# A raw-weight projection stage with six places for adaLN weights, its mixer steps placed anew over 24 chunks, and the recurrence in four pairs

**Profile.** The page is one execution under the profiler, slowest core; times in us unless marked ns, Lnnn a source line. Parts: engine busy times, 40 slices in busy tenths (PEclk is TensorE's granted clock), DMA queues, the critical chain, the costliest instruction groups (busy, mean ns, idle before and its releaser), DMA issues.

```text
span 2439.1 us, 35552 instructions
## 1 busy us (share of the span) xinstructions
PE 2323.8 (95%) x12570; PEld 1980.5 (81%) x12570; DVE 1778.3 (73%) x2217; ACT 951.4 (39%) x1101; POOL 203.3 (8%) x177
## 2 busy tenths in 40 slices
PE   5998988989999999999989999998999999999998
PEld 3667777778888888888878888787888888888887
DVE  6735377998887888778896665688887666666667
ACT  2011135344433443344455455434443334433443
POOL 0000001510000000000240000042000000000014
PEclk9999899999999999999999999999999999999999
DMA  9976577867777777777766666665776555555554
GB/s 372 422 279 258 205 299 277 321 234 285 278 284 279 284 284 268 285 279 288 276 223 263 255 246 233 243 227 225 289 285 245 186 187 187 186 188 188 189 204 156
DMA packets 86616, 619.79 MB, mean 254 GB/s; under 512 B 10264, under 2 KB 10520, under 8 KB 11544
## 3 DMA queue, kind: packets, MB, share of 16 engines
q1 hardware_dynamic: 85680, 617.79, 66.9%
q10 hardware_dynamic: 872, 1.15, 0.1%
HBM read 616.80 MB, written 2.10 MB: 254 GB/s over the span
## 4 chain that ended last, share of the span: by engine, by line
PE 78%; DVE 11%; DMA 7%; issue 3%; ACT 2%; SPq 0%; DVEq 0%; POOL 0%; POOLq 0%; ACTq 0%
PE ps L1032 45%; PE ps L1030 11%; PE ps L1035 11%; DMA adaw<-ada_dram 7%; DVE adaw L609 4%; PE ps L969 3%; DVE wlow L601 3%; PE ps L982 2%; ACT whigh L423 1%; DVE work L726 1%; PE ps L946 1%; DVE hn L732 1%; PE ps L993 1%; DVE work L639 0%; PE ps L999 0%
## 5 line engine op out<-in xcount | busy, mean ns | idle before, releaser
L423 ACT ACTIVATE whigh<-raw 128x1024 fp32r<-128x1024 f32 x704 | 744.7, 1061 | 1102.3 <-PE ps L1032 1062.1
L601 DVE TENSOR_TENSOR wlow<-raw,whigh 128x1024 fp32r<-128x1024 f32 x704 | 878.7, 1266 | 365.0 <-ACT whigh L423 354.7
L1032 PE MATMUL ps<-hn,whigh 128*128 128x512 f32 x3232 | 1018.3, 396 | 1.7 <-DVE wlow L601 1.7
L1032 PE MATMUL ps<-mid,whigh 128*128 128x512 f32 x1856 | 588.9, 397 | 10.6 <-DVE wlow L601 10.6
L1032 PEld LDWEIGHTS ps<-hn,whigh 128*128 128x128 f32 x3232 | 493.2, 189 | 2.7 <-issue 2.6
L609 DVE CUSTOM_DVE_ANT_0 adaw<-adaw,cact 128x2048 f32<-128x2048 f32 x176 | 406.2, 2309 | 115.2 <-DMA adaw<-ada_dram 115.1
L1030 PE MATMUL ps<-hn,wlow 128*128 128x256 f32 x1616 | 449.7, 278 | 0.0
L1035 PE MATMUL ps<-hn,wlow 128*128 128x256 f32 x1616 | 448.1, 277 | 0.0
L1030 PEld LDWEIGHTS ps<-hn,wlow 128*128 128x128 f32 x1616 | 303.4, 188 | 73.9
L1035 PEld LDWEIGHTS ps<-hn,wlow 128*128 128x128 f32 x1616 | 303.8, 188 | 69.2
L1032 PEld LDWEIGHTS ps<-mid,whigh 128*128 128x128 f32 x1856 | 285.3, 189 | 15.1 <-issue 9.8
(11 more groups left out here) (215 smaller groups left out, 1450.4 us busy)
## 6 DMA issues: line engine op xcount, KB each, us to landing
raw<-wts_dram SPq DMA_DIRECT2D x386, 1024.0 KB, 4.8
adaw<-ada_dram SPq DMA_DIRECT2D x176, 1024.0 KB, 6.7
raw<-ada_dram SPq DMA_DIRECT2D x16, 1024.0 KB, 12.5
work<-wts_dram SPq DMA_DIRECT2D x6, 1024.0 KB, 11.5
x<-xT_dram SPq DMA_DIRECT2D x4, 512.0 KB, 11.4
out_dram<-x SPq DMA_DIRECT2D x4, 512.0 KB, 2.6
cact<-c_row_dram SPq DMA_DIRECT2D x1, 1024.0 KB, 5.3
work<-lru_w_dram ACTq DMA_DIRECT2D x1, 1024.0 KB, 4.8
```

What stands on the lines that cost most here:

```text
L423: act.activation(whigh[:, (2 * s + h) % 4, :], raw[:, s, h * HALF:(h + 1) * HALF], ACT.Copy)\
L601: dve.tensor_tensor(wlow[:, half, :], raw[:, s, h * HALF:(h + 1) * HALF], whigh[:, half, :].bitcast(F32), ALU.subtract).then_inc(S["low_re ...
L1032: ins = pe.matmul(ps[:, s, :], whigh[:, half, w], src[:, kk, :, :], start=kk == 0, stop=kk == kts - 1, skip_group_check=True)
```

**Old kernel.**

| what | value |
|---|---|
| median of 3 runs | 2442.7 us (2438.53 to 2443.05) |
| the profiled execution, its span | 2440.77 us, 2439.1 us |
| TensorE matmul busy | 2323.8 us (95%) |
| VectorE busy | 1778.3 us (73%) |
| ScalarE busy | 951.4 us (39%) |
| mean DMA rate | 254 GB/s |
| DMA rate of the first two fortieths (the prologue) | 372 and 422 GB/s |
| raw-weight stage, first to last of its matmuls | 145.5 to 387.1 us |
| first matmul of `out0` | 395.3 us |

**Task.**

```python
c_act = jax.nn.silu(c)
shift, scale, gate = jnp.split(c_act @ ada_w[layer, 0] + ada_b[layer, 0], 3, axis=-1)
hn = rmsnorm(x, norm_g[layer, 0]) * (1.0 + scale) + shift

# mixer of layer 0
proj = h @ w_in                                    # 2048 -> 5128
xa, ya, q, k, v, o, ig, fg = jnp.split(proj, cuts, axis=-1)
xa = causal_depthwise_conv(xa, conv_w, conv_b)     # width 4
out_a = rglru(xa, gate_w, gate_b, lam) * gelu(ya)  # r, i = sigmoid(block-diagonal gates of xa)
                                                   # a = exp(8 r log_sigmoid(lam)); u = sqrt(1 - a^2) i xa
                                                   # state_t = a_t state_{t-1} + u_t
hb = mlstm_chunkwise(q, k, v, ig + mgb[0], fg + mgb[1])   # 4 heads
out_b = norm(hb) * sigmoid(o)
mix = jnp.concatenate([out_a, out_b], axis=-1) @ w_out
x = x + gate * mix                                 # then SwiGLU, then layer 1 (attention, SwiGLU)
```

**Patch.** The 24 chunks become numbered slots. Tables say how many units each slot takes and which mixer steps each engine runs in it, before or after the eviction of the chunk. The units get six places: the two of `adaw`, and four more in the memory of `whigh` and `wlow`, which hold nothing before `out0`; a load may run up to six units ahead. `XC` (convolution and recurrence) and the gate weights `GW` move out of `work` into the unused half of `hn`, so the recurrence no longer waits for the mLSTM output to leave `XC` and `QK`. Tanh of `o`, the first convolution tap and GeLU are done in the chunk's eviction instead of a separate pass. The recurrence runs in four pairs on PSUM banks 6 and 7 instead of two groups of four on banks 4 to 7. The number of bytes, units and matmuls stays.

```diff
+FULL_UNITS = (1, 2, 1, 2, 2, 2, 1, 2, 1, 2, 1, 2, 1, 1, 1, 1, 1, 1, 2, 1, 2, 2, 1, 1)
+FULL_PE = {0: [("gate_sums", None)], 1: [("gate_rows", None)], 3: [("head", 0)], 5: [("head", 1)], 7: [("head", 2)], 9: [("head", 3)],
+           11: [("head", 4)], 12: [("lru", 0)], 13: [("head_roots", None)], 14: [("lru", 1)], 15: [("mlstm_out", None)],
+           16: [("lru", 2)], 18: [("lru", 3)]}
+FULL_ACT_FIRST = {11: [("head", 4)], 13: [("lru_roots", 0)], 15: [("lru_roots", 1)], 17: [("lru_roots", 2)], 18: [("lru_out", 0)],
+                  19: [("lru_roots", 3), ("lru_out", 1)], 20: [("lru_out", 2), ("lru_out", 3)], 21: [("lru_out", 4)],
+                  22: [("lru_out", 5)], 23: [("lru_out", 6)]}
+FULL_ACT = {1: [("gate_rows", None)], 3: [("head", 0)], 5: [("head", 1)], 7: [("head", 2)], 9: [("head", 3)], 12: [("lru", 0)],
+            13: [("head_roots", None)], 14: [("lru", 1)], 16: [("mlstm_low", None), ("lru", 2)], 18: [("lru", 3)],
+            23: [("lru_out", 7)]}
+FULL_DVE = {1: [("gate_sums", None)], 2: [("gate_rows", None)], 4: [("head", 0)], 6: [("head", 1)], 8: [("head", 2)],
+            9: [("conv", 0)], 10: [("head", 3), ("conv", 1)], 11: [("conv", 2)], 12: [("head", 4), ("conv", 3)],
+            13: [("lru", 0), ("conv", 4), ("gated", None)], 14: [("head_roots", None), ("lru_end", 0), ("conv", 5)],
+            15: [("lru", 1), ("conv", 6)], 16: [("mlstm_out", None), ("lru_end", 1), ("conv", 7)],
+            17: [("mlstm_low", None), ("lru", 2)], 18: [("lru_end", 2), ("lru_out", 0)], 19: [("lru", 3), ("lru_out", 1)],
+            20: [("lru_end", 3), ("lru_out", 2), ("lru_out", 3)], 21: [("lru_out", 4)], 22: [("lru_out", 5)],
+            23: [("lru_out", 6)], 24: [("lru_out", 7)]}
+FULL_RING = 6
...
-    body(IN0, "o", 0, 0, 16, 6, inner={0: ("gate_sums", None), 1: ("gate_rows", None), 3: ("head", 0)})
-    body(IN0 + 1, "o", 0, 1, 19, 6, inner={1: ("head", 1), 3: ("head", 2)})
-    body(IN0 + 2, "x_branch", 0, 0, 22, 6, inner={0: ("head", 3), 2: ("head", 4), 3: ("head_roots", None)})
-    body(IN0 + 3, "x_branch", 0, 1, 25, 6, inner={1: ("mlstm_out", None), 3: ("conv", None)})
-    body(IN0 + 4, "y_branch", 0, 0, 28, 6, inner={1: ("lru", 0), 3: ("lru_out", 0)})
-    body(IN0 + 5, "y_branch", 0, 1, 31, 4, inner={0: ("lru", 1), 3: ("lru_out", 1)})
+    for j in range(6):
+        body(IN0 + j, FULL[j // 2], 0, j % 2, 0, 0)
...
+        with nc.sbuf_tensor("adaw_more", [P, FULL_RING - 2, D], F32) as adaw_more:
+            pass
         whigh = sb("whigh", [P, 4, HALF], F32R)
...
-        QK, XC, X, Y = (work[:, i:i + 8, :] for i in (0, 8, 16, 24))
-        GW = QK
+        O, X, Y = (work[:, i:i + 8, :] for i in (8, 16, 24))
+        GW, XC = lru_space[:, 0:8, :], lru_space[:, 8:16, :]
...
+            def load_unit(u):                                   # on SyncE
+                place, loaded, _ = full_place(u)
+                k = u - EARLY
+                if k < 2 or k >= 5 * FULL_RING + 2:
+                    sp.wait_ge(S["unit_done"], u - 2 + 3)
+                elif k >= FULL_RING:
+                    sp.wait_ge(S["unit_done"], u - FULL_RING + 3)
+                sp.dma_start(place, ada[u, :, :]).then_inc(loaded, 16)
+
+            def full_body(n):                                   # on SyncE
+                for s in range(CH):
+                    sp.wait_ge(S["halves_multiplied"], n * 8 + 2 * s + 2 + CREDIT)
+                    sp.dma_start(raw[:, s, :], wts[n * CH + s + CH + KT, :, :]).then_inc(weight_loaded[s], 16)
+                    for u in full_units(n * CH + s):
+                        ahead = u + FULL_RING
+                        if ahead < EARLY + 5 * FULL_RING + 2:
+                            load_unit(ahead)
...
+            def full_body(n, kind, i):                          # on ScalarE
+                for s in range(CH):
+                    m, slot = 4 * i + s, n * CH + s
+                    chunk = ps[:, s, 0:T]
+                    if splits_ahead(n, s, kind, 0):
+                        split(*split_lead(n, s))
+                    for stage in FULL_ACT_FIRST.get(slot, ()):
+                        between(*stage)
+                    act.wait_ge(S["halves_multiplied"], n * 8 + 2 * s + 2 + CREDIT)
+                    if kind == "o":
+                        act.activation(O[:, m, :], chunk, ACT.Tanh, scale=0.5).then_inc(S["chunks_evicted"], 1)
+                    elif kind == "x_branch":
+                        act.activation(X[:, m, :], chunk, ACT.Copy)
+                        act.activation(XC[:, m, :], chunk, ACT.Identity, scale=convw[:, m, 3:4], bias=convw[:, m, 4:5])\
+                           .then_inc(S["chunks_evicted"], 1)
+                    else:
+                        act.activation(Y[:, m, :], chunk, ACT.Gelu_apprx_tanh).then_inc(S["chunks_evicted"], 1)
+                    for stage in FULL_ACT.get(slot, ()):
+                        between(*stage)
...
+            def full_body(n, kind):                             # on VectorE
+                for s in range(CH):
+                    slot = n * CH + s
+                    if splits_ahead(n, s, kind, 0):
+                        split(*split_lead(n, s))
+                    unit(full_units(slot)[0])
+                    for stage in FULL_DVE.get(slot, ()):
+                        between(*stage)
+                    for u in full_units(slot)[1:]:
+                        unit(u)
```

More of the change, by code:

```diff
@@ L133, in run_stream @@
         b = g * 3 + (IN1 + 2)
[L134 to L137, removed]
+        body(b, "vs", 0, g, g * 3 + 74, 2, inner={1: [("scores", g)]})
+        body(b + 1, "q", 0, g + 1, g * 3 + 75, 2, inner={1: [("sums", g)]})
+        body(b + 2, "k", 0, g + 1, g * 3 + 76, 2, inner={1: [("values", g)]})
+    body(IN1 + 11, "vs", 0, 3, 83, 2, inner={1: [("scores", 3)]})
     between("last_sums", 3)
@@ L149, in split_lead, with full_units @@
     return n + (s + 2) // CH, (s + 2) % CH
+def full_units(slot):
+    first = EARLY + sum(FULL_UNITS[:slot])
+    return range(first, first + FULL_UNITS[slot])
 def splits_ahead(n, s, kind, units):
@@ L169, in bass_trunk @@
         x = sb("x", [P, KT, T])
-        with nc.sbuf_tensor("hn_full", [P, KT, T], F32) as hn_full:
+        with nc.sbuf_tensor("hn_full", [P, KT, T], F32) as hn_full, nc.sbuf_tensor("lru_space", [P, KT, T], F32) as lru_space:
             pass
         hn = sb("hn", [P, KT, 2, T], F32R)
+        with nc.sbuf_tensor("mid_space", [P, KT, 2, T], F32) as mid_space:
+            pass
         mid = sb("mid", [P, KT, 2, T], F32R)
         raw = sb("raw", [P, CH, D])
+        with nc.sbuf_tensor("adaw_more", [P, FULL_RING - 2, D], F32) as adaw_more:
+            pass
         whigh = sb("whigh", [P, 4, HALF], F32R)
@@ L204, in bass_trunk @@
         ada_loaded = [sem(f"ada_loaded{s}") for s in range(2)]
+        more_loaded = [sem(f"more_loaded{s}") for s in range(FULL_RING - 2)]
         names = """c_loaded norm_consts_loaded small_loaded lru_w_loaded stored
@@ L242, in m_square_sum, with lru_gates @@
             return head2_squares[:, :] if h == 2 else work[:, 30 + h, :]
+        def lru_gates(n):
+            return ps[:, 6 + n % 2, 0:T], ps[:, 6 + n % 2, T:2 * T]
         s_vtok = flat(work[:, 12:16, :]).rearrange("p (j n) -> p j n", j=2)
@@ L279, in unit_place, with full_place @@
             return raw[:, slot, :], weight_loaded[slot], u // 4
+        def full_place(u):
+            k = u - EARLY
+            slot = k % FULL_RING if k < 5 * FULL_RING + 2 else k % 2
+            if slot < 2:
+                return adaw[:, slot, :], ada_loaded[slot], EARLY_LOADS + (k // FULL_RING if k < 5 * FULL_RING + 2 else FULL_LOADS - 1)
+            return adaw_more[:, slot - 2, :], more_loaded[slot - 2], k // FULL_RING
         def start_place(k):
@@ L287, in bass_trunk @@
         START_LOADS = KT // 3
+        ADA_LOADS = EARLY_LOADS + FULL_LOADS - (EARLY + sum(FULL_UNITS)) // 2
         def weight_count(n, s):
@@ L300, in _ @@
             sp.dma_start(gains[:, :, :], norm_g).then_inc(S["norm_consts_loaded"], 16)
+            def load_unit(u):
+                place, loaded, _ = full_place(u)
+                k = u - EARLY
+                if k < 2 or k >= 5 * FULL_RING + 2:
[11 more added lines that the diff above has]
+                            load_unit(ahead)
+                    if n * CH + s == 21:
+                        for u in range(EARLY + 5 * FULL_RING + 2, EARLY + sum(FULL_UNITS)):
+                            load_unit(u)
             def body(n, kind, q, i, pair, units, fresh=False, inner={}):
+                if kind in FULL:
+                    return full_body(n)
                 for s in range(CH):
                     if units >= 0:
[L306 to L309, removed]
+                        sp.wait_ge(S["low_ready"], n * 8 + 2 * s + 2)
                         sp.dma_start(raw[:, s, :], wts[bass.ds(n * CH + s + CH + KT, 1), :, :].rearrange("a p n -> p (a n)"))\
@@ L341, in between @@
```

(152 more changed lines are left out.)

26 lines of the change are left out of this document (13 added, 13 removed).

**Effect.** Faster: a run takes 1.8% less time than it did.

The kernel after takes 2395.5 us (2394.7 to 2396.2), the kernel before 2441.7 us in that comparison: a ratio of 0.9817, with a 95% interval of 0.9804 to 0.9830, or 46.1 us less.

What follows compares the result with a forecast made beforehand. TensorE was to bound the raw-weight stage at about 206 us; of up to 44 us to win (29 waits, 15 clock), some 6 were kept back, so a gain of 38 us gave 2404.7 us, predicted as 2405, range 2394 to 2420.

Steps and rivals of the forecast that it cites:

- TensorE's five waits of 29 us: Raw-weight stage, 145 to 395 us: TensorE waits of 3.94, 4.02, 4.18, 8.75 and 8.26 us, put down to late adaLN loads.
- The fifth wait: At the output projection: TensorE's wait of 8.26 us, for the end of the recurrence and the split weights.
- TensorE then bounds the stage: Raw-weight stage: with the waits gone, TensorE's 221 us busy at clock 0.93 become about 206 us at full clock.
- 29 and 15 were forecast: Raw-weight stage: the most to win, up to 44 us, as 29 us of TensorE waits and 15 of slow clock.
- Some 6 us are left for short waits: Recurrence pairs and mLSTM output, slots 13 to 16: some 6 us kept back for short waits and lost clock.
- Everything behind the output projection's start is only moved: Behind the output projection: work unchanged and starting earlier, so the whole 38 us gain reaches the kernel's end.
- The new tables give each step a chunk's time between its engines: Mixer steps of the raw-weight stage: nearly every step gets about 7 us between its engines.
- The rival, a jam in the in-order SyncE queue: Raw chunk held behind a unit whose place VectorE frees late: some 2 us per slot over 24, about 2490 us; slower: 0.04.
- The 276 reckoned with: DMA in the raw-weight stage: about 58 MB in some 210 us, 276 GB/s, against 253 there before and 422 in the prologue.

**Why the prediction was right, and which terms were off.**

The main cause: the adaLN loads were issued too late, and VectorE, which works in program order, waited for them in front of mixer steps that TensorE needed. With the early loads into six places alone, and the old steps untouched, the kernel took 2397.6 us, 42.2 us less than before; the whole change brings 46.1.

- *TensorE's five waits of 29 us are behind late adaLN loads, and six places take them away.* Right for the four waits inside the stage, which six places took away with the old steps too. With the steps merely put ahead of the units on VectorE, loads as late as before, the kernel took 2408.8 us and these four were gone as well: the order made the lateness dear. In the kernel after, the stage has one wait of 0.27 us, and VectorE's waiting for loads went from 99.0 to 7.8 us. The fifth wait, 8.26 us in front of the output projection, is held less directly. The trace names no releaser ("issue"), but the program wants VectorE's second low part of the weights there, and VectorE ends it at 395.23 us (392.87 plus 2.36) before the change, 0.1 us ahead of TensorE's start:

```profile
392.87 2.36 DVE L601 TENSOR_TENSOR wlow<-raw,whigh 128x1024 fp32r<-128x1024 f32 x2
```

  It waits for no load in the 9 us before that, but comes late to this work. With the steps put first this wait was 10.44 us, with each load two units earlier in the two old places 7.48; with six places and the old steps it was 1.15.
- *TensorE then bounds the stage, at about 206 us, its busy time at full clock.* Right: it is busy for 207.73 of 208 us. Waits fell by 28.9 us (29.15 to 0.27), busy time by 13.4 (221.17 to 207.73), where 29 and 15 were forecast. Right behind the five waits of before, for some 3 to 6 us each, the granted clock was 0.58, 0.50, 0.63, 0.51 and 0.50; 0.50 is the lower of its two levels, 1.2 GHz. Over the stage it was 0.93 with the five waits, 1.00 without them, and 0.81 in the kernel with the new tables and late loads, where TensorE waited 107.0 us. The Trainium skill, "TensorE: Matmul & The Clock Gate", Part 1, says that the clock's gate follows how busy TensorE has been of late. The trace agrees.
- *Some 6 us are left for short waits where a step has one chunk's time, and for clock lost with them.* Mis-sized: 0.3 us of waits were left. The recurrence pairs and the mLSTM output in slots 13 to 16 did not hold up TensorE at all.
- *Everything behind the output projection's start is only moved.* This step failed by some 3 us. Before, the first 32 matmuls of the projection with high weights began slowly behind the wait of 8.26 us, the first ones at 0.63 us each; now they take about 0.40 us from the start. Group view of both, before and after (busy us, mean ns, idle before):

```profile
L946 PE MATMUL ps<-mid,whigh 128*128 128x512 f32 x32 | 14.0, 470 | 8.3 <-issue 8.3
```

```profile
L1030 PE MATMUL ps<-mid,whigh 128*128 128x512 f32 x32 | 11.2, 396 | 0.3 <-issue 0.3
```

  With the matmuls by low weights between them, this part took 14.10 us before (395.33 to 409.43, granted clock 0.79) and 11.17 after (352.68 to 363.85, clock 1.00): 2.9 us less. With the 42.65 us by which the projection starts earlier, that makes 45.6 of the 45.9 us by which the spans differ; 0.6 of the 42.65 lie ahead of the stage, which began at 144.95 us instead of 145.51. So the gain of 46 us is above the 44 that the forecast held to be the most there was to win: it kept back 6 us that were not needed, and put the slow start of the projection at nothing. The measured time is 9 us under the forecast one and only 1.5 us inside the stated range.
- *The new tables give each step a chunk's time between its engines, and so belong to the gain.* That half of the argument failed. The old steps with early loads reach 2397.6 us (ratio 0.9812 to 0.9845) against 2395.5 with the new ones (0.9804 to 0.9830), which overlap. With the loads as late as before, the new tables took 2534.8 us, 95 us more than the kernel before. No gain of the tables is shown; and they need loads that run ahead.
- *The rival, a jam in the in-order SyncE queue.* It did not come: the queue waited 0.6 us for VectorE to free places, against 49.4 before, and the DMA engines moved 297 GB/s over the stage. The 276 reckoned with took a load for 1.0 million bytes; one of 128x2048 float32 is 1.05 million, so 58 of them in 210 us are 290 GB/s.

What stays open: whether the new tables, pairs and memory are worth anything beside the early loads. The medians of the two kernels are 2.0 us apart and their gains over the kernel before 3.9 us (46.1 and 42.2), measured in two comparisons whose intervals overlap, so this is not told from nothing. The parts of the new steps were also not taken apart from one another.

**What to carry to other kernels.**

Two places hide too little if a load is issued only when the work of its own step is under way: ask at which event a load is issued, and count its lead. In this kernel, moving the loads two units up the queue, with the same two places, brought 35.7 us. VectorE then waited 46.6 us for loads, against 99.0 when the two places were filled late. The Trainium skill, "Trainium Kernel Development and Optimization", Best Practices, advises to double-buffer so that DMA overlaps compute. The traces agree as far as the second place is filled early.

On an engine that works in order, put what another engine waits for ahead of what waits for a DMA; here that alone brought 29.4 us. And before spacing steps further apart, see that nothing in front of them is released by the engine that waits for them, as the 95 us of the new tables with late loads show.

**What the runs showed of the hardware that was not expected.**

The cost of the waits is not only the waits. In the kernel with the new tables and late loads TensorE stood still for 107.0 us, and its busy time for the stage's matmuls was 237.28 us at a granted clock of 0.81, against 207.73 at 1.00 in the kernel after: another 29.6 us.

Loads that ran ahead landed later each (medians of 8.1 to 8.5 us for 1 MB in the kernel after, against 6.9 us before), with the DMA engines 97% busy in the first 62 us at 392 GB/s, and no matmul of the stage waited for it.
